# A core's own rows picked by matmuls out of all 256 rows, in place of a second load of 48 of them

### What does this kernel compute?

```python
xn = rms_norm(x, attn_norm_gain[l])                      # x: 256 x 2048
z = jnp.einsum('bsd,de->bse', xn, w_in[l])
q, k, v, qi, ki, wi, pu, qm = split_columns(z, IN_SPLITS)
...
p_out = multiscale_pool_mixer(pu, pool_w[l], pool_scale[l])   # means over the last 2, 4, 8, 16 rows, less the row
...
x = x + jnp.einsum('bse,ed->bsd', mixed, w_out[l])
hn = rms_norm(x, ffn_norm_gain[l])
x = x + peer_ffn(hn, peer_w_q[l], peer_sub_keys_1[l], peer_sub_keys_2[l], peer_u[l], peer_v[l])
```

### What does the change do?

The 48-row load and its statistics go. `sel`, the 0/1 and window matrix of the core, grows from 48 x 160 to 256 x 160 (two blocks of 128 partitions, in `mem_rows`), and each product over 48 partitions becomes two accumulated products over 128 partitions each, on `x_rows`. The scaled copy `sel_r` is made from the statistics of all rows, which are now taken earlier on ScalarE and VectorE.

```diff
@@ SyncE @@
                 if n == 0:
-                    sp.dma_start(x_own, a["x_own"]).then_inc(own_in, 16)
-                    sp.dma_start(sel, a["sel"]).then_inc(own_in, 16)
+                    sp.dma_start(sel, a["sel"].rearrange("p (b n) -> p b n", b=SB)).then_inc(sel_in, 16)
...
                     if b == 0:
-                        sp.wait_ge(o_ssq_done, 1)
                         sp.wait_ge(ssq_done, SB)
@@ TensorE @@
-            pe.wait_ge(own_in, 32)
-            for j in range(J):
-                ins = mm(bank[4][quad(j), :], sel[:, 0:T], x_own[:, j * C:(j + 1) * C], start=True, stop=True)
+            pe.wait_ge(sel_in, 16)
+            for b in range(SB):
+                for j in range(J):
+                    ins = mm(bank[4][quad(j), :], sel[:, b, 0:T], x_rows[:, b, j * C:(j + 1) * C], start=b == 0, stop=b == SB - 1)
             ins.then_inc(resid_psum, 1)
             keys_unit(0)
...
-                    ins = mm(bank[6 + m % 2][:, i * SEL_W:(i + 1) * SEL_W], x_own[:, k * P:(k + 1) * P], sel_r, start=True, stop=True)
+                    for b in range(SB):
+                        ins = mm(bank[6 + m % 2][:, i * SEL_W:(i + 1) * SEL_W], x_rows[:, b, k * P:(k + 1) * P], sel_r[:, b, :],
+                                 start=b == 0, stop=b == SB - 1)
                 ins.then_inc(own_psum, 1)
@@ ScalarE @@
             split_keys_unit(0)
-            act.wait_ge(own_in, 32)
-            run(x_junk[0:OWN, :], x_own, ACT.Square, accum_out=o_ssq).then_inc(o_ssq_done, 1)
-            act.wait_ge(o_var_done, 1)
-            run(o_rstd, o_var, ACT.Sqrt).then_inc(o_std, 1)
+            row_squares(x_rows, x_in, 0, x_junk)
+            row_std(0)
             act.wait_ge(resid_psum, 1)
             run(resid, bank[4], ACT.Copy).then_inc(resid_evac, 1)
-            act.wait_ge(o_ssq_done, 1)
-            row_squares(x_rows, x_in, 0, x_junk)
             act.wait_ge(w_ki_in, 16)
             run(w_ki_split[:, :, 0:64], w_ki[:, :, 0:64], ACT.Copy).then_inc(wki_hi_done, 1)
-            row_std(0)
             split_keys_unit(1)
@@ VectorE @@
             split_keys_unit(0)
-            dve.wait_ge(o_ssq_done, 1)
-            variance(o_var, o_ssq, D).then_inc(o_var_done, 1)
-            dve.wait_ge(o_std, 1)
-            link(nc.vector.reciprocal(o_rstd, o_rstd))
-            dve.wait_ge(own_in, 32)
-            ts(sel_r, sel, o_rstd, None, ALU.mult).then_inc(sel_done, 1)
+            row_rstd(0)
+            dve.wait_ge(sel_in, 16)
+            tt(sel_r, sel, rstd[:, 0:SB].unsqueeze(2).to_broadcast([P, SB, SEL_W]), ALU.mult).then_inc(sel_done, 1)
...
-            row_rstd(0)
             dve.wait_ge(wki_hi_done, 1)
```

More of the change, by code:

```diff
@@ L41 @@
 SEL_W = T + J * T
-HALO = max(POOL_WINDOWS)
-OWN = HALO + T
 KI_W = 64 + IDX_HEADS
@@ L53 @@
 EARLY = [("ident", P), ("gain_a", KT)]
-SEL = [("sel", SEL_W)]
 LATE = [("gain_m", KT), ("adm", S // 64), ("rope_k", SB * 2 * 64), ("rope_q", 2 * 64), ("rope_ki", SB * 2 * 32),
@@ L58 @@
 SPREAD = [("head_gain", 4 * DH), ("pool_scale", P), ("resid", C)]
-WIDTH = dict(EARLY + SEL + LATE + SPREAD)
+WIDTH = dict(EARLY + LATE + SPREAD)
 FIRST, N_EARLY, N_CONST = {}, 0, 0
-for _name, _w in EARLY + SEL + LATE + SPREAD:
+for _name, _w in EARLY + LATE + SPREAD:
     FIRST[_name] = N_CONST
     N_CONST += _w
-N_EARLY = FIRST["sel"]
-N_LATE, N_SPREAD = FIRST["sel"] + SEL_W, FIRST["head_gain"]
+N_EARLY = FIRST["gain_m"]
+N_LATE, N_SPREAD = FIRST["gain_m"], FIRST["head_gain"]
 UNITS = []
@@ L148, in build @@
         ident, gain_a, gain_m, adm = const("ident"), const("gain_a"), const("gain_m"), const("adm")
-        sel = const("sel")[0:OWN, :]
+        sel, sel_r = (mem_rows[:, 1, i * SB * SEL_W:(i + 1) * SB * SEL_W].rearrange("p (b n) -> p b n", b=SB) for i in range(2))
         rope_k = const("rope_k").rearrange("p (b n f) -> p b n f", b=SB, n=2)
@@ L157, in build @@
         iota, pool_scale, resid = const("iota"), const("pool_scale"), const("resid")
-        x_own, x_junk = mem_rows[0:OWN, 1, :], mem_rows[:, 0, :]
+        x_junk = mem_rows[:, 0, :]
         mem_junk = tmp[:, :, :].rearrange("p a n -> p (a n)")
-        sel_r = sb("sel_r", [P, SEL_W])[0:OWN, :]
         tmask = sb("tmask", [P, T])
@@ L167, in build @@
         stat = sb("stat", [P, 100])
-        o_ssq, o_var, o_rstd = stat[0:OWN, 96:97], stat[0:OWN, 97:98], stat[0:OWN, 98:99]
         ssq, var, rstd = stat[:, 0:4], stat[:, 4:8], stat[:, 8:12]
@@ L264, in build @@
         ki_half_psum, ki_half_evac = sem("ki_half_psum"), sem("ki_half_evac")
-        own_in, wi_psum, wi_evac = sem("own_in"), sem("wi_psum"), sem("wi_evac")
-        o_ssq_done, o_var_done, o_std = sem("o_ssq_done"), sem("o_var_done"), sem("o_std")
+        sel_in, wi_psum, wi_evac = sem("sel_in"), sem("wi_psum"), sem("wi_evac")
         ki_psum, ki_evac, ki_roped, ki_t, kiT_evac = (sem(x) for x in ("ki_psum", "ki_evac", "ki_roped", "ki_t", "kiT_evac"))
@@ L1233, in constants @@
         sel = np.concatenate([eye[:, own]] + [pool[g][:, own] for g in range(J)], axis=1)
-        sel = np.concatenate([np.zeros((HALO, SEL_W), np.float32), sel])[c * T:c * T + OWN]
         adm = np.where(np.arange(S // 64) <= c * T // 64, 0.0, NOT_ADMISSIBLE).astype(np.float32)
         cores.append({
-            "ident": np.eye(P, dtype=np.float32), "sel": sel, "adm": np.tile(adm, (P, 1)),
+            "ident": np.eye(P, dtype=np.float32), "sel": by_rows(sel), "adm": np.tile(adm, (P, 1)),
             "rope_k": by_rows(rope_a), "rope_q": np.tile(rope_a[own].reshape(T, -1), (J, 1)),
@@ L1298 @@
             "c_early": np.concatenate([parts[n] for n, _ in EARLY], axis=1),
-            "sel": fixed["sel"], "x_own": np.concatenate([np.zeros((HALO, D), np.float32), rows])[c * T:c * T + OWN],
+            "sel": fixed["sel"],
             "c_late": np.concatenate([parts[n] for n, _ in LATE], axis=1),
```

### What did one profiled run look like?

How to read it: one execution, slowest core, us unless ns; L and a number is a source line. 1 busy time by engine, 2 the same in 40 slices (tenths; PEclk the granted TensorE clock), 3 DMA queues, 4 the chain that set the end, 5 groups by cost and what they waited for, 6 DMA issues and landing times.

```text
span 481.0 us, 5162 instructions; the slowest of 8 cores (475.0 to 481.0 us)
## 1 busy us (share of the span) xinstructions
PE 301.7 (63%) x2182; PEld 156.0 (32%) x2182; DVE 166.6 (35%) x304; ACT 85.1 (18%) x218; POOL 60.7 (13%) x68
## 2 busy tenths in 40 slices
PE   3689999888999999899548630003666300025655
PEld 3367666555656757762213210000000000000000
DVE  2732632337661101100104249994000377750000
ACT  3931352435231304220200000100000000000000
POOL 0000000000000000000000573343332233310000
PEclk9678999997888888788665655555555555555555
DMA  8999999999999999999999999999999999999994
GB/s 231 315 317 353 342 344 341 339 313 338 333 348 341 337 307 281 317 341 341 342 345 343 343 302 338 347 345 344 345 341 319 333 347 343 341 346 335 343 320 170
DMA packets 22064, 157.68 MB, mean 328 GB/s; under 512 B 2476, under 2 KB 2656, under 8 KB 3048
## 3 DMA queue, kind: packets, MB, share of 16 engines
q1 hardware_dynamic: 12824, 90.23, 56.1%
q0 software_dynamic: 9216, 67.11, 41.0%
HBM read 157.07 MB, written 0.26 MB: 327 GB/s over the span
## 4 chain that ended last, share of the span: by engine, by line
DMA 42%; PE 40%; DVE 8%; another core or an unknown queue 3%; POOL 2%; ACT 2%; issue 2%; SPq 0%; DVEq 0%; POOLq 0%; ACTq 0%
DMA kz<-in_u,region_a 19%; DMA ring<-in_v,region_a 10%; PE acc L447 7%; DMA mem_rows<-in_w 7%; PE acc L407 6%; DMA ring<-in_w 5%; PE bank L581 4%; PE bank L661 4%; PE bank L707 3%; DVE ring L1184 2%; PE bank L632 2%; PE bank L417 2%; PE acc L594 2%; DVE XT_lo L972 2%
## 5 line engine op out<-in xcount | busy, mean ns | idle before, releaser
L364 POOL DMA_INDIRECT ring<-in_u,region_a x20 | 18.9, 943 | 290.6 <-DVE region_a L1176 267.2
L707 PE MATMUL bank<-ring,region_b 128*32 128x512 f32 x160 | 38.7, 1061 | 23.0 <-DMA ring<-in_v,region_a 23.0
L1184 DVE SCALAR_TENSOR_TENSOR ring<-ring,acc 128x2048 f32<-128x2048 f32 x20 | 45.2, 2286 | 20.6 <-DMA ring<-in_u,region_a 20.6
L707 PE MATMUL bank<-mem_rows,region_b 128*32 128x512 f32 x24 | 5.8, 1060 | 53.8 <-DVE region_b L1194 51.1
L447 PE MATMUL acc<-ring,region_b 128*128 128x512 f32 x64 | 33.5, 685 | 0.0
L707 PE MATMUL bank<-kT,region_b 128*32 128x512 f32 x16 | 3.9, 1062 | 44.7 <-DVE region_b L1194 43.6
L949 DVE TENSOR_TENSOR w_lo<-ring,w_hi 128x1024 fp32r<-128x1024 f32 x16 | 19.1, 1222 | 34.3 <-ACT w_hi L714 34.3
L714 ACT ACTIVATE region_a<-region_a 128x16 f32<-128x16 f32 x4 | 0.9, 216 | 148.0 <-DVE mem_rows L1184 98.9
L364 POOL DMA_INDIRECT ring<-in_v,region_a x20 | 18.7, 936 | 41.4 <-DVE ring L1184 41.1
L407 PE MATMUL acc<-w_hi,XT_hi 128*128 128x512 f32 x64 | 21.9, 424 | 1.9 <-DVE w_lo L949 1.9
L707 PEld LDWEIGHTS bank<-ring,region_b 128*32 128x32 f32 x160 | 4.0, 140 | 57.7 <-DMA ring<-in_v,region_a 57.7
(11 more groups left out here) (266 smaller groups left out, 493.2 us busy)
## 6 DMA issues: line engine op xcount, KB each, us to landing
ring<-in_w SPq DMA_DIRECT2D x63, 1024.0 KB, 23.2
x_rows<-in_w SPq DMA_DIRECT2D x4, 1024.0 KB, 16.4
mem_rows<-in_w SPq DMA_DIRECT2D x4, 1024.0 KB, 21.4
ownT<-in_w SPq DMA_DIRECT2D x3, 1024.0 KB, 25.5
kz<-in_w SPq DMA_DIRECT2D x3, 1024.0 KB, 27.6
kT<-in_w SPq DMA_DIRECT2D x3, 1024.0 KB, 29.2
x_rows<-in_x SPq DMA_DIRECT2D x2, 1024.0 KB, 7.9
mem_rows<-in_mem SPq DMA_DIRECT2D x2, 1024.0 KB, 13.6
```

The lines of the kernel that those rows point to most:

```text
L364: pool.indirect_dma_start(out=slot(n), out_offset=None, in_=a[x], in_offset=bass.IndirectOffsetOnAxis(ap=routed[g]["e"][:, k:k + 1], axis= ...
L707: ins = mm(bank[5][quad(c), :], act_s[:, k, :], slot(n)[:, c * C:(c + 1) * C], start=g == 0 and k == 0, stop=g == GROUPS - 1 and k == TOPK ...
L1184: stt(slot(n), slot(n), 1.0, acc[:, :], ALU.mult, ALU.mult, accum_out=routed[g]["h"][:, k:k + 1]).then_inc(u_used, 1)
```

### How fast was the old version?

| | before |
|---|---|
| time, median of 3 | 480.44 us |
| profiled execution: span of the slowest core | 481.0 us (475.0 to 481.0 over the cores) |
| its busy time: TensorE, VectorE, ScalarE, GpSimd | 301.7, 166.6, 85.1, 60.7 us |
| DMA: bytes, mean rate | 157.68 MB, 328 GB/s |
| chain that ended last: DMA, TensorE, VectorE | 42%, 40%, 8% |
| loads of mem: median from issue to landing | 13.6 us |

### Faster or slower?

New time over old: 1.018, so slower.

The changed kernel takes 490.31 us (median of 4 runs, 489.97 to 490.68), the kernel before 480.88 us beside it (median of 4): the ratio is 1.018 with a 95% interval of 1.014 to 1.022, so the change costs about 9 us. In single executions of any of these kernels a pair or a die of cores can run at a lower granted clock, and the ratios leave out the runs judged disturbed in that way; with the changed kernel every one of the four runs had such a pair, also the two that the ratio keeps.

What follows compares the result with a forecast made beforehand. The weight stream near the DMA limit, with TensorE nearly as full, was taken to bound the kernel. Some 4 us of TensorE delay at the x_rows release, less 0.8 us traffic and slack, added about 3 us: 483.3 us, range 479.5 to 486.5.

Steps and rivals of the forecast that it cites:

- The direction: For the whole kernel: slower by over 0.3% with chance 0.60, within 0.3% 0.23, faster by over 0.3% 0.17.
- The traffic: In the weight stream: second load of 48 rows and a small matrix go, a larger matrix comes; 0.26 MB less, 0.8 us.
- The forecast's other side: At the x_rows release: outstanding loads ride over the delay, only smaller traffic shows, 479.4 us; faster by over 0.3% had 0.17.
- TensorE is about 6 us late at 42 us: Before the key half: doubled selections add about 6.5 us of TensorE work, about 0.5 us comes back from moved statistics.
- Some 4 us remain at the release of x_rows and lengthen the gap in the stream, nearly one for one.: At SyncE's wait for x_rows: TensorE regains only 1.9 us of data waits; the remaining delay lengthens the stream's gap.
- The queue of loads running dry behind the later load of mem: Second load of mem, waiting for the last own product, goes out near 41 us instead of 34.34, the queue almost empty.

### Why was the prediction right or wrong?

**The main cause.** With the change, one pair of cores is granted 0.81 of TensorE's full clock from about 45 us on, where the first cores of the kernel before fell to that level at 119 us. In each of the four runs one pair ended at 484 to 489 us, while the other six cores ran the same program in 474.9 to 478.8 us, no slower than the cores of the kernel before. The program works in rounds of one key unit (the products of one weight unit that make keys of all 256 rows) and two own units (those for the core's own 32 rows). On the slowest core the lower clock makes each round 0.95 us longer (8.54 against 7.59 us). The last product on the x buffer ends at 176.1 us instead of 165.9 us, and the weight stream, which waits for that buffer, falls to DMA shares of 0.58 and 0.73 between 160 and 200 us, where a core at full clock had 1.00. By 200 us this core has moved 3.1 MB less than the slowest core before, its saved 0.26 MB aside, which is 9 us of transfer; the kernel takes 490.3 us against 480.9.

**The direction** was forecast right, slower, but the time was 490.3 us against a forecast of 483.3 with a range of 479.5 to 486.5. That the sign came out was luck: the delay from which it was reckoned did not come, and what did come, the earlier fall of the clock on one pair, stands nowhere in the forecast.

**The traffic** was rightly sized (157.42 MB against 157.68, 0.26 MB less) and shows in no time: the six cores outside the late pair averaged 476.7 us over the four runs, the six fastest of the kernel before 476.8 us over its 24 runs without a late pair. The forecast's other side, 479.4 us, is also 0.2 us lower than 480.44 less the 0.8 us of this traffic.

**The step that failed: "TensorE is about 6 us late at 42 us".** The forecast doubled the times of the two selections at the clock of the kernel before, and took every later product to run as before. The extra work is there: the residual selection took 3.24 instead of 1.93 us and the own products, which pick and scale the core's own rows, 8.85 instead of 5.63 us, 4.5 us together instead of the 6.5 forecast. But the first own unit starts at 42.4 us, before at 42.0 us, and over the eight cores at 41.8 to 43.6 us against 41.1 to 43.6. Two stretches gave the time back. From the first key product to the first own product, in which the clock rises from 0.5 to 1.00, it took 5.6 us instead of 8.4 (5.6 to 6.4 over the cores, before 6.8 to 8.4), so that the own products started no later than before. And the clock stayed at 1.00 through them, where it had fallen to 0.5 in the narrower ones: the products that follow them (the key half of the index) took 4.0 us instead of 5.4, and the wait ahead of these shrank from 2.2 to 1.6 us. The change of the clock, which the forecast put at nothing without a reason, was first worth all of the added work, and then cost 9 us.

**"Some 4 us remain at the release of x_rows and lengthen the gap in the stream, nearly one for one."** The place was right: this release is where TensorE's delay turns into time. The size was not: the delay there was 10.2 us on the slowest core. Of it 7.0 us had come by 122 us, behind the rounds at 0.81, and 3.3 us came next: this core fell from 0.81 to 0.50 for 7 us just as products began that so took 10.8 us instead of 7.5. And the rule had a bound that the forecast missed. In the traces before and after, cores that free the buffer anywhere from 154.8 to 165.4 us end at 475.0 to 478.8 us without any order among them, and those at 165.9, 171.8 and 176.1 us end at 481.0, 485.3 and 488.5 us, about 0.7 us for each further one. A delay like the one forecast was made by itself, with a pause of 4.5 us put ahead of the key half: there all cores were 5 to 6 us late at 48 us; six of them, at full clock, ended at 475.5 to 478.0 us all the same, and the two that fell at about 116 us freed the buffer at 171.7 us and ended at 485.4 and 487.0 us.

**The queue of loads running dry behind the later load of mem** did not come in this kernel: the load went out at 36.8 us (34.3 before), not near 41, and the DMA share of this core stayed at 0.98 or more from 20 to 100 us. With the products of the kernel before issued twice over 48 partitions it did come: there the load went out at 40.9 to 44.7 us, and the share fell to 0.46 on one core between 38 and 46 us. That kernel took 490.1 us, and in its trace the late cores at full clock ended at 476.9 to 481.1 us and those at 0.81 at 481.9 to 485.3 us.

**What made the clock fall early** is shown in part. It does not take the doubling: with each product made over one block of 128 rows only, as many products as before, one pair was late in all four runs and the kernel took 488.0 us. It does take the width, as far as one comparison tells: with these products cut to 48 partitions, loads and statistics as changed, the key half ran near half clock as in the kernel before, no core showed 0.81 before 200 us in the profile, and the kernel took 481.8 us, with a late pair in 1 of 10 runs. That kernel was timed on another chip than the one with 488.0 us, and more of its cores multiply zeros; neither was separated. And the width is not enough: the kernel before with its own products over 128 partitions and nothing else changed held 1.00 through the key half on six of eight cores and had a pair at 0.81 from 72 us on in its profile, but took 482.3 us, 0.3% more than the kernel before, with 5 of 10 runs at 483 to 487 us. What makes the late pair come in all four runs of the changed kernel on top of the width, the earlier statistics, the wider residual selection or the doubling, was not separated. Nor is it shown by what route the full clock before 45 us leads to the fall: the single trace with the pause, in which the key half ran at 0.5, had no fall before 115 us, but five of the six runs of that kernel had late pairs. The kernel before is not free of them either: in 4 of the 28 runs made of it beside the experiments one pair lay above 482 us.

### What carries over to other kernels?

Where matmuls are moved or widened, read the granted clock core by core and by stretch, and count its changes as part of the cost: here 4.5 us of extra TensorE work delayed the next stage by 0.4 us because the clock rose with it, and then 9 us were lost on one pair of cores because the clock fell later. The slowest core sets the time, so a change that leaves six cores as they were and makes a pair slip in every run loses. To price a delay on an engine that feeds a stream, find the release at which the stream really waits and how late that may be before it costs anything; the cores of one profile, with their different delays, give a first estimate of that bound.

### What did the runs show of the hardware?

- **Behind narrow products the clock was at half, behind wide ones mostly not.** 64 products over 48 partitions, issued without a break between 29.7 and 41.5 us, began at 1.00 and ended at 0.5 (evictions 1.63 us, then 3.20 us apart). 64 products over 128 partitions, most of whose moving operand is zero, took 8.85 us at 1.00 throughout. With 32 products over 48 partitions the clock was 0.50 between 36 and 38 us on all eight cores of both such traces; with 32 over 128 partitions it fell to 0.5 on one core of eight in one trace and on two of eight in the other.
- **Cores fall in pairs.** Cores 2 and 3 at 45 us in the changed kernel, cores 6 and 7 at 39 us with half its products, cores 4 and 5 at 72 us in the kernel before with wider products: each time both cores of the pair went from 1.00 to 0.81 within about half a microsecond, each on its own time from its first instruction, and none of the other six was held at 0.81 before 119 us. In the kernel before, three pairs fell between 119 and 120.5 us.
- **The level stays.** Once at 0.81, a pair kept it or a lower level up to 180 us in all three of these traces.
